# Waits per K block and a new order of ScalarE's turns in a hybrid S5, convolution and SwiGLU layer

**Profile.** The page is one execution under the profiler, slowest core; times in us unless marked ns, Lnnn a source line. Parts: engine busy times, 40 slices in busy tenths (PEclk is TensorE's granted clock), DMA queues, the critical chain, the costliest instruction groups (busy, mean ns, idle before and its releaser), DMA issues.

```text
span 1788.1 us, 26810 instructions; the slowest of 8 cores (1784.5 to 1788.1 us)
## 1 busy us (share of the span) xinstructions
PE 1748.3 (98%) x10024; PEld 866.9 (48%) x10024; DVE 697.5 (39%) x870; ACT 515.3 (29%) x971; POOL 119.6 (7%) x262
## 2 busy tenths in 40 slices
PE   5999999999999999999999999999999999999998
PEld 3687655544444444444444444444444444444443
DVE  4576888988887324428410101010010100101023
ACT  4783665655656320015300000000000000101010
POOL 1000000000000011100000000000000000000000
PEclk9999999999999999999999999999999999999999
DMA  9638444366777759948934446465565423434467
GB/s 234 187 129 161 68 88 81 64 135 122 138 133 152 158 102 195 231 81 240 238 61 83 75 71 108 84 109 88 88 110 86 71 36 74 85 65 82 81 143 237
DMA packets 88382, 213.41 MB, mean 119 GB/s; under 512 B 34432, under 2 KB 35072, under 8 KB 84000
## 3 DMA queue, kind: packets, MB, share of 16 engines
q0 software_dynamic: 31744, 121.71, 41.3%
q1 hardware_dynamic: 52192, 82.73, 15.9%
q10 hardware_dynamic: 4320, 7.24, 1.1%
HBM read 299.67 MB, written 33.62 MB: 186 GB/s over the span
## 4 chain that ended last, share of the span: by engine, by line
PE 91%; DMA 3%; ACT 2%; issue 1%; DVE 1%; POOL 0%; SPq 0%; ACTq 0%; DVEq 0%; POOLq 0%
PE ps L1599 34%; PE ps L1129 21%; PE ps L1606 16%; PE ps L1431 6%; PE ps L1332 3%; PE ps L541 3%; PE ps L535 2%; DMA wus<-w_in 2%; PE ps L1326 2%; PE ps L1298 1%; PE ps L941 1%; DMA xin<-xseq 1%; DMA wfo<-w_ffn_out 1%; PE ps L850 0%; PE ps L1552 0%
## 5 line engine op out<-in xcount | busy, mean ns | idle before, releaser
L1599 PE MATMUL ps<-hN,wf 128*128 128x512 bf16 x2816 | 608.1, 379 | 0.0
L1599 PEld LDWEIGHTS ps<-hN,wf 128*128 128x128 bf16 x2816 | 274.9, 98 | 332.3
L1129 PE MATMUL ps<-hT,wr 128*128 128x512 bf16 (+1 forms) x1920 | 375.9, 351 | 0.0
L1606 PE MATMUL ps<-wfo,agr 128*128 128x512 bf16 x1408 | 304.2, 379 | 0.3 <-DMA wfo<-w_ffn_out 0.3
L1682 DVE TENSOR_TENSOR agr<-ps,sgt 128x512 bf16<-128x512 f32 x88 | 60.7, 691 | 536.7 <-PE ps L1599 530.4
L1129 PEld LDWEIGHTS ps<-hT,wr 128*128 128x128 bf16 x1920 | 179.9, 97 | 167.5 <-issue 0.4
L1606 PEld LDWEIGHTS ps<-wfo,agr 128*128 128x128 bf16 x1408 | 137.5, 98 | 166.8 <-issue 0.7
L1649 ACT ACTIVATE sgt<-ps 128x512 f32<-128x512 f32 x88 | 52.3, 597 | 536.3 <-PE ps L1599 536.3
L1431 PE MATMUL ps<-wo,mgd 128*128 128x512 bf16 x512 | 111.6, 379 | 0.6 <-DVE mgd L1400 0.6
L1691 DVE TENSOR_TENSOR facc<-ps,gp2a 128x512 f32<-128x512 f32 x24 | 16.6, 692 | 212.2 <-ACT sqj L1658 212.2
L1658 ACT ACTIVATE sqj<-ps 128x512 bf16<-128x512 f32 x32 | 19.1, 596 | 267.0 <-PE ps L1606 267.0
(11 more groups left out here) (213 smaller groups left out, 1361.9 us busy)
## 6 DMA issues: line engine op xcount, KB each, us to landing
wf<-w_ffn_in POOLq DMA_DIRECT2D x88, 512.0 KB, 6.0
wr<-w_in POOLq DMA_DIRECT2D x52, 512.0 KB, 7.0
wfo<-w_ffn_out POOLq DMA_DIRECT2D x16, 1408.0 KB, 12.4
xb<-xT SPq DMA_DIRECT2D x16, 512.0 KB, 4.4
yc_d<-keep SPq DMA_DIRECT2D x32, 256.0 KB, 4.5
yr<-yc_d SPq DMA_DIRECT2D x32, 256.0 KB, 12.6
wo<-w_o POOLq DMA_DIRECT2D x16, 512.0 KB, 16.8
xr<-xseq SPq DMA_DIRECT2D x16, 512.0 KB, 9.7
```

Of the source, the lines that this page charges most:

```text
L1129: ins = e.matmul(d_bank(k, name)[:, 0:hi - lo], lhsT=w[:, q, :], rhs=src[:, q, lo:hi], start=q == 0, stop=q == nk - 1)
L1599: ins = e.matmul(k.ps[n % 6][:], lhsT=w[:, q, :], rhs=k.hN[:, q, 512 * blk:512 * blk + 512], start=q == 0, stop=q == 15)
L1606: ins = e.matmul(k.ps[t][:], lhsT=k.agr[:, 11 * kc + q, 128 * t:128 * t + 128], rhs=k.wfo[kc][:, q, :], start=kc == 0 and q == 0, stop=kc ...
```

**Timings so far.**

| | before |
|---|---|
| median of the runs | 1789.36 us |
| lowest run | 1788.87 us |
| profiled execution, its own time | 1789.13 us |
| its span, slowest core | 1788.1 us |
| spans of the eight cores | 1784.5 to 1788.1 us |
| TensorE matmul, busy | 1748.3 us, 98% |
| VectorE, busy | 697.5 us, 39% |
| ScalarE, busy | 515.3 us, 29% |
| GpSimd, busy | 119.6 us, 7% |
| chain that ended last: TensorE | 91% |
| matmul of the up projection (L1332), mean | 379 ns, 256 of them |
| matmul of the output projection (L1431), mean | 379 ns, 512 of them |

**Task.**

```python
h = rms_norm(h_stream, g_mix_pre)
proj = h @ w_in                                        # (B, L, 8192)
u_s, x_c, b_c, c_c, gl_s, gl_c = split(proj)
y_s = gelu(s5_bidirectional(u_s, ...))                 # 64 groups, 64 complex states, two directions
y_s = y_s * sigmoid(y_s @ w_glu + b_glu)
y_s = y_s @ w_s_up                                     # up projection
y_c = (b_c * centred_dwconv3(c_c * x_c)) @ w_c_up
merged = sigmoid(gl_s + gb_s) * y_s + sigmoid(gl_c + gb_c) * y_c
h_stream = h_stream + rms_norm(merged @ w_o, g_mix_post)   # output projection
h = rms_norm(h_stream, g_ffn_pre)                      # second norm
gate, up = split(h @ w_ffn_in)
h_stream = h_stream + rms_norm((silu(gate) * up) @ w_ffn_out, g_ffn_post)
return h_stream[:, N_META:]
```

**Modification.** Three kinds of edits. In the up projection (`pe_m`) TensorE waited once, ahead of its first matmul, for the last block of g3 in the second column block; now each of the eight matmuls of feature block m = 0 waits for the g3 block that it reads, in its own column block. In the output projection (`pe_w`) the wait for feature block 15 of mgd stands ahead of the sixteenth matmul, and one for block 14 ahead of the first. The order in TURNS changes at these places:

- TensorE: the transposes of the second norm's first tile come after 20 blocks of the output projection in place of 19.
- ScalarE, stages P and T: the second copy of Vst for group 2 comes ahead of the fifth table step of that round, and both copies of Vst for group 5 come ahead of five table steps.
- ScalarE, stages S and T: two Xt readouts of group 7 come ahead of a sine table and a readout of the input projection.
- ScalarE and VectorE, stages W, F and G: the copy of the first tile's hN comes later, after steps of the next tile and of the output projection.

```diff
--- before.py
+++ after.py
@@ -1326,9 +1326,9 @@
                 ins = e.matmul(pb[:], lhsT=k.wg[gi][:, q, :], rhs=k.hT[:, q, cs], start=q == 0, stop=q == 15)
         else:
             e.wait_ge(k.sig("d_ws%d" % (m % 5)).sem, k.sig("d_ws%d" % (m % 5)).of(m))
-            if m == 0:
-                e.wait_ge(vM.sem, vM.of("g3", 7, 1))
             for q in range(8):
+                if m == 0:
+                    e.wait_ge(vM.sem, vM.of("g3", q, blk))
                 ins = e.matmul(pb[:], lhsT=k.ws[m % 5][:, q, :], rhs=k.g3[:, q, cs], start=q == 0, stop=q == 7)
         ins.then_inc(pM.up(kind, m, blk), 1)
         yield
@@ -1425,9 +1425,12 @@
         else:
             e.wait_ge(k.sig("vW").sem, k.sig("vW").of(*W_USES[n - 6]))
         if nb == 0:
-            e.wait_ge(k.sig("vM").sem, k.sig("vM").of("mg", 15, t // 4))
+            e.wait_ge(k.sig("vM").sem, k.sig("vM").of("mg", 14, t // 4))
         e.wait_ge(k.sig("d_wo%d" % nb).sem, k.sig("d_wo%d" % nb).of(3))
         for q in range(16):
+            if nb == 0 and q == 15:
+
+                e.wait_ge(k.sig("vM").sem, k.sig("vM").of("mg", 15, t // 4))
             ins = e.matmul(k.ps[n % 6][:], lhsT=k.mgd[:, t, q, :], rhs=k.wo[4 * nb + q // 4][:, q % 4, :], start=q == 0, stop=q == 15)
         ins.then_inc(pW.up(t, nb), 1)
         yield
@@ -2123,14 +2126,14 @@
         "S2 P1 U1 S2 U2 S2 P1 U2 P1 U8 S1 U1 S2 U1 S2 U1 S1 U2 S1 U15 S1 U5 P1 U3 S2 P1 S1 U1 S1 U1 S2 U4 P1 U2 P1 U2 S2 U1 S2 U1 S2 U3 S1 U16 S1 U4 P1 U1 S2 "
         "P1 U1 S2 U1 S2 U2 P1 U1 P1 U2 S1 U1 S2 U1 S2 U1 S1 U1 S1 U11 S1 U3 P1 U2 S2 P1 U1 S2 U1 S2 P1 U1 P1 U4 S2 U1 S2 U1 S2 U1 S1 U11 S1 U3 P1 U3 S2 P1 U1 "
         "S2 U1 S2 P1 U1 P1 U4 S2 U1 S2 U1 S2 U1 S1 U10 S1 U2 P1 U4 S2 P1 S1 U1 S1 U1 S2 P1 U1 P1 U4 S1 U1 S2 U1 S2 U1 S1 U1 S1 P1 U5 P1 U5 S1 U1 S2 U3 S2 P1 U1 "
-        "S2 U2 P1 U4 S2 U1 S2 U1 S2 U1 S1 U8 S1 U18 M64 W19 F2 W3 F2 W1 F2 W3 F2 W1 F2 W3 F2 W2 F2 O3 F2 O301 ",
+        "S2 U2 P1 U4 S2 U1 S2 U1 S2 U1 S1 U8 S1 U18 M64 W20 F2 W2 F2 W1 F2 W3 F2 W1 F2 W3 F2 W2 F2 O3 F2 O301 ",
     "act":
         "N21 U3 N1 U1 N2 U2 N1 P1 N1 U1 N1 U1 N2 U2 Q2 N1 U2 Q2 U1 X1 U1 X1 U2 X1 R1 Q3 X1 U1 Q1 U2 X1 U2 X1 U2 R1 U2 Q1 U2 Q1 U2 Q1 U2 Q1 U1 X2 P1 Q2 P2 X1 R1 "
         "X3 Q2 P1 X1 R1 X3 T5 U11 P4 T4 U2 T4 P1 T2 S2 T1 U1 S2 T1 U1 T1 P1 U1 T4 P1 T1 P1 S8 U2 S8 T9 U5 T4 S1 T1 U1 T4 U1 P2 U1 S2 P1 S2 P5 U3 S3 U1 S4 U1 S9 "
-        "T9 U5 T2 S1 T6 P1 U2 T1 P1 S3 P2 S1 U2 P2 U1 P2 S12 U2 S4 T9 U5 T4 S1 T5 P2 U1 S2 P2 S2 U1 P4 U1 S5 U1 S2 T1 S9 T2 U1 T6 U3 T2 S1 T1 U1 T5 P1 T1 P1 U1 "
-        "S2 P2 S2 P2 U1 P2 U1 S6 U1 S10 T4 U1 T5 U2 T2 U1 T1 S1 T1 U1 T4 P1 T1 P1 U1 S2 P2 S2 P2 U1 P2 U1 S6 U1 S10 T4 U1 T5 U2 T2 U1 S1 T2 P1 T1 U1 T3 P1 T1 "
-        "S3 P2 U1 S1 P4 U1 S2 U1 S5 U1 S9 T4 P1 U1 T4 P1 U1 T1 P2 U2 T1 U1 T1 S1 U1 S2 T1 U1 S2 T1 P2 U1 P2 U1 S1 U1 S3 U1 S7 U1 S5 U4 S2 U5 M1 U4 M24 W16 F1 "
-        "W1 F1 G1 F1 W2 F1 G1 F1 G1 W1 F1 W1 F1 W1 G2 W1 F2 G1 W1 G1 F1 W1 F1 W1 G2 W1 F1 G1 W1 G1 F1 W2 G1 F2 W2 F1 G4 O129 ",
+        "T9 U5 T2 S1 T6 P2 U2 T1 S3 P2 S1 U2 P2 U1 P2 S12 U2 S4 T9 U5 T4 S1 T5 P2 U1 S2 P2 S2 U1 P4 U1 S5 U1 S2 T1 S9 T2 U1 T6 U3 T2 S1 T1 U1 T5 P1 T1 P1 U1 "
+        "S2 P2 S2 P2 U1 P2 U1 S6 U1 S10 T4 U1 T5 U2 T2 U1 T1 S1 T1 U1 P2 T5 U1 S2 P2 S2 P2 U1 P2 U1 S6 U1 S10 T4 U1 T5 U2 T2 U1 S1 T2 P1 T1 U1 T3 P1 T1 "
+        "S3 P2 U1 S1 P4 U1 S2 U1 S5 U1 S9 T4 P1 U1 T4 P1 U1 T1 P2 U2 T1 U1 T1 S1 U1 S4 T1 U1 T1 P2 U1 P2 U1 S1 U1 S3 U1 S7 U1 S5 U4 S2 U5 M1 U4 M24 W16 F1 "
+        "W1 F1 G1 F1 W2 G2 W1 F2 F1 W1 F1 W1 G2 W1 F2 G1 W1 G1 F1 W1 F1 W1 G2 W1 F1 G1 W1 G1 F1 W2 G1 F2 W2 F1 G4 O129 ",
     "dve":
         "Q1 N25 P2 N3 P1 N1 Q1 N1 Q1 N2 Q2 N1 Q5 U1 Q1 U1 Q7 U1 Q1 U1 Q1 U1 P1 U1 P1 U1 P1 U1 P2 U1 P1 U1 P2 U1 Q1 U2 Q1 U1 P1 U1 Q1 U1 Q1 P1 U1 Q1 U1 P2 U1 Q1 "
         "U1 P1 U1 P1 U1 P1 U1 P1 U1 P1 U1 P2 U1 T1 U1 P1 U1 P1 U1 P1 U1 P1 U1 P2 U1 P1 U1 P1 U1 P4 U2 T1 U3 K1 U1 T1 U1 T1 S3 K1 S2 U1 K2 U1 S2 U1 S1 T1 U1 S1 "
@@ -2139,7 +2142,7 @@
         "S1 T1 U1 S1 P1 U1 S1 U1 S1 U2 T1 P2 T1 P2 U1 P2 S2 P1 U1 S1 K2 S1 K1 S1 U1 K1 S2 P1 S1 P1 U1 S2 T1 S1 U1 S1 U1 S1 T1 S1 U1 S1 P1 S1 P1 U1 T1 S2 P3 U1 "
         "P2 T1 P1 U1 P2 S2 K2 S1 U1 K2 S2 P1 U1 S2 P1 S1 U1 S2 T1 S1 U1 S2 U1 S2 T1 U1 S1 P1 T1 P1 S2 U1 P3 U1 P1 T1 P2 U1 P2 S2 K2 S1 U1 K2 S2 P1 U1 S2 P1 S1 "
         "U1 S2 T1 S1 U1 S2 U1 S2 T1 U1 S1 P1 S2 T1 P1 U1 P4 U1 P1 T1 P3 U1 S1 K2 S1 K1 S1 U1 K1 S2 P1 S1 U1 S1 P1 S1 P1 U1 S2 T1 S1 U1 S2 T1 S2 P1 S1 P1 S2 T1 "
-        "P3 S2 K2 S2 K2 S14 M80 W15 F1 W1 F3 G1 W1 G1 F2 G2 F2 W2 F1 G1 F2 G1 W2 F2 G2 W1 G2 F2 G1 F1 W1 F2 W1 G2 W1 F2 G2 W1 G2 F1 G1 W1 F1 G1 W1 F1 G1 F2 G1 "
+        "P3 S2 K2 S2 K2 S14 M80 W15 F1 W1 F3 G1 W1 G1 F2 G2 W2 F2 G1 F1 F2 G1 W2 F2 G2 W1 G2 F2 G1 F1 W1 F2 W1 G2 W1 F2 G2 W1 G2 F1 G1 W1 F1 G1 W1 F1 G1 F2 G1 "
         "W2 F2 W1 F1 G1 W1 G6 O154 ",
     "pool":
         "E6 W8 D63 M1 D1 M1 D1 M1 D1 M1 D2 M26 O104 ",
```

**Forecast.** TensorE was taken to bound the kernel nearly everywhere, so only its closed idle time counts: 1.7 + 0.6 + 0.8 + 1.4 = 4.5 us. From 1789.36 us that gave 1784.9 us, range 1783.0 to 1787.6.

**Effect.** The kernel needs nearly the same time, 0.19% less.

The changed kernel takes 1786.49 us (median) where the kernel before takes 1790.13 us in the runs beside it: 3.64 us less, a ratio of 0.9981 with a 95% interval of 0.9974 to 0.9987. It is faster by a fifth of a per cent. Five of the 22 executions of each kernel fell in a slower state of the chip, and the ratio and its interval are taken from the other 17 of each.

What follows compares the result with a forecast made beforehand.

Steps and rivals of the forecast that it cites:

- What bounds it: Nearly whole kernel: TensorE, busy 98% of the span, chain of waits through it 91%; only its closed idle time is gained.
- The up projection, forecast 1.7 us: First up projection: waiting per K block in its own half starts matmuls against blocks made earlier, winning all 1.7 us.
- The output projection, forecast 0.6 us: First output projection: fifteen matmuls can go ahead of the wait for the last merged block, winning 0.6 us.
- The scan stage, forecast 1.4 us: Scan: moved Vst copy (0.61 us) and Xt readouts (1.04 us) end waits; counted 1.4, as in-order ScalarE can now stand.
- The second norm, forecast 0.8 us won: Second norm's first transposes: one more output block ahead, over 3 us long, covers their 0.8 us wait.
- Nothing to give it back later: After the norm: TensorE hardly waits, so nothing of the 4.5 us sum is lost again.
- The way to a slower kernel that the prediction named: ScalarE stands at copies moved too early, delaying others; waits between matmuls cost issue time: some 6 us lost, 1791 us.

**Why the prediction was right in its time and wrong in two steps.**

**The main cause.** The kernel became faster because three places at which TensorE stood idle closed: 1.9 us ahead of the up projection, 1.6 us in the scan stage, 0.8 us ahead of the output projection. A fourth place, the second norm, became 0.4 us longer. 1.9 + 1.6 + 0.8 - 0.4 = 3.9 us on an undisturbed core (one without a late load or a low clock), against 3.64 us measured in the medians (1790.13 to 1786.49 us). The parts were also measured one by one. With the two moved waits alone the first and third stretch, with ScalarE's new order in the scan alone the second, and with the norm's old order put back the fourth came out the same to 0.1 us on undisturbed cores.

**What bounds it.** The prediction argued that TensorE is busy for 98% of the span and that only its own idle time can be won. That held: between the stages touched nothing moved (49.0 us from the last Vst to the first GLU matmul in both kernels), and the feed-forward part took 608.7 us in both. The Trainium skill, in "Perfetto Trace Analysis", section "Optimization Strategy", says to look for gaps on the engine that bounds a stretch and for the semaphore that each one waits on; the traces agree with it as far as which gaps counted.

**The up projection, forecast 1.7 us, measured 1.9.** TensorE waited for the last of the eight blocks of g3, the GLU's result that the up projection reads, and that wait went whole. The first matmuls need blocks made earlier, and by the time TensorE has come to the eighth block of the second half, VectorE has made it. With the two waits alone changed, this stretch was 28.0 us on all eight cores against 29.9, so per-block waits between matmuls cost nothing visible. The row of the wait said 1.73 us, and the other 0.2 us can be read off the kernel before (core 3):

```profile
655.62 5.56 PE L1298 MATMUL ps<-gT,wgl 128*128 128x512 bf16 x25
662.91 4.26 PE L1332 MATMUL ps<-g,ws 128*128 128x512 bf16 x19 [1.73 <-DVE g L1370]
```

The idle time is counted from the end of the last matmul, 379 ns behind its start, while the 25 matmuls in 5.56 us start some 216 ns apart. The next one could have started 0.16 us before that end, so a wait behind such matmuls costs its row and 0.16 us more.

**The output projection, forecast 0.6 us, measured 0.8** for the stretch that leads to it (83.6 to 82.8 us). Fifteen matmuls cover the last block of mgd, the merged activations that VectorE makes. The row says 0.61 us on six of eight cores, and the same 0.16 us come on top. On the other two the wait was 1.3 us, and it is gone there too.

**The scan stage, forecast 1.4 us, measured 1.6.** Of the two waits named, 0.61 us for a copy of the matrix Vst and 1.04 us for a readout of its products (Xt), both went, and 0.26 us came back as a wait on the copies of another matrix (Mst). These lines are of core 3, first TensorE in the kernel before, then ScalarE and TensorE in the changed one:

```profile
567.70 0.68 PE L941 MATMUL ps<-Ub,Vst 128*64 128x129 bf16 x8 [1.05 <-ACT Xt L981]
```

```profile
564.20 0.85 ACT L981 ACTIVATE Xt<-ps,sm 128x260 f32<-128x260 f32 x2 [0.64 <-PE ps L941]
566.52 0.42 PE L941 MATMUL ps<-Ub,Vst 128*64 128x129 bf16 x8
570.76 0.62 PE L850 MATMUL ps<-M,Wt 64*128 64x128 bf16 x16 [0.26 <-ACT Mst L811]
```

The loss that was forecast is there: ScalarE stood 0.64 us at a readout moved up, whose product was not done. But counted from the first Vst matmul its Mst copies end only 0.2 us later, while TensorE comes to them 1.9 us sooner, so the new wait is mostly TensorE's own earlier arrival. What the sum lacked is the time right behind the wait of 1.05 us: the eight matmuls there took 0.68 us and take 0.42 us now. With ScalarE's new order alone the stage took 404.5 to 404.7 us against 406.2.

**The second norm, forecast 0.8 us won, measured 0.4 us lost. This is the first step that failed.** The prediction said that one more output block ahead of the first tile's transposes covers the wait, and stopped there. The wait did go at the first tile, and a wait of 1.22 us came at the second, whose transposes still stand after 22 output blocks. These are ScalarE and VectorE on core 3, first of the kernel before, then of the changed kernel. L1488 and L1491 are the square root for a tile's first statistic, L1532 and L1535 make xg, a tile's normed rows that the transposes read, L1486 copies transposed rows (hN) out of PSUM, and L1527 is a tile's residual:

```profile
817.56 0.19 ACT L1488 ACTIVATE sg<-sg 128x1 f32<-128x1 f32 x1
```

```profile
820.69 2.35 DVE L1532 SCALAR_TENSOR_TENSOR xg<-os,sg,gfpre 128x2048 bf16<-128x2048 f32 x1
```

```profile
814.98 1.00 ACT L1486 COPY hN<-ps 128x1024 bf16<-128x1024 bf16 x1
815.87 0.21 ACT L1491 ACTIVATE sg<-sg 128x1 f32<-128x1 f32 x1
```

```profile
814.18 0.15 DVE L1516 TENSOR_REDUCE sg<-ssq 128x1 f32<-128x4 f32 x1
...
816.59 2.48 DVE L1527 SCALAR_TENSOR_TENSOR os<-os,sg,xr 128x1024 f32<-128x1024 f32 x2 [0.24 <-DVE sg L1519]
818.99 2.35 DVE L1535 SCALAR_TENSOR_TENSOR xg<-os,sg,gfpre 128x2048 bf16<-128x2048 f32 x1
```

TensorE had done 19 output blocks at 812.33 us in the kernel before and at 808.96 us in the changed one (the first tile's transposes at 812.41, less one block of 3.45 us). Counted from there, tile 2's square root starts at 5.23 us before and at 6.91 us after, and tile 1's xg is done at 10.71 us before and at 12.38 us after, 1.7 us later both times. In ScalarE's new order the square root stands behind a readout of 0.60 us and the copy of the first tile's hN. The sum that the root reads was made at 814.33 us, and the root started at 815.87 us. The copy itself waited for nothing, as the transposes that it reads had begun at 812.41 us and taken 1.06 us; so it was its place in the order that held the root. The residual of tile 2 waits for that root, and on VectorE tile 1's xg stands behind the residual. So the new order that came with the move and freed TensorE at one tile delayed, through two other engines, the rows for the next. In the kernel before that tile had 1.35 us of room; now TensorE arrives 0.65 us sooner and the rows come 1.67 us later, which leaves TensorE 0.97 us short before the signal between the engines is counted. Two runs bear on this. With only the norm's old order put back, on all three engines, the stretch from the first output to the first feed-forward matmul fell from 118.1 to 117.7 us on all eight cores. With tile 1's xg put ahead of tile 2's residual, the second tile's wait vanished, which shows that it hung on the place behind the residual, but the third tile then waited 1.55 us and the stretch rose to 118.5 us: the order has too little room to be mended by this swap. That the root was late by its place on ScalarE is read from the trace; no run moved it alone. The Trainium skill, in "TensorE: Matmul & The Clock Gate", section "Architectural detail: the array is 16× 32×32, not 1× 128×128", calls the queues of ScalarE and VectorE strictly first in, first out; the traces agree, with a square root of 0.2 us held behind a readout of 0.60 us and a copy of 1.00 us.

**Nothing to give it back later. This is the second step that failed.** The prediction counted on TensorE hardly waiting again behind the places touched. Six kernels with the moved waits were profiled: the changed one, the one with these waits alone, and four that differ from the changed one in an order. On 24 of their 48 cores TensorE stands 0.2 to 1.5 us, some 50 us behind the first up matmul, for one block of the up projection's weights. In the changed kernel it is three cores of eight, with 0.2, 0.4 and 0.6 us; this is core 3:

```profile
712.26 3.61 PE L1332 MATMUL ps<-g,ws 128*128 128x512 bf16 x16 [0.40 <-DMA ws<-w_s_up]
```

In the two kernels with the old waits none of 16 cores has it. TensorE comes to this block 1.9 us sooner in its own stage, and the load does not always; that this is the cause is argued from the counts, as no run moved the load.

**The sum.** 4.5 us were forecast, the stretches add up to 3.9 us and the medians to 3.64 us. The time forecast, 1784.9 us, was 1.6 us under the 1786.49 us measured and within the range of 1783.0 to 1787.6 us; half of that distance is there because the kernel before took 1790.13 us in the runs beside the changed one and not 1789.36 us. That it came so near was partly luck: the norm's 0.8 us with the wrong sign, 1.2 us in all, were half made up by three terms that were each 0.2 us too small. The way to a slower kernel that the prediction named, ScalarE standing at work moved up too early, took part in a wait of 0.26 us and did not cost 6.

**What the total can and cannot show.** The kernels with a part of the change alone (the moved waits, the scan's order, all but the norm) gave ratios of 0.9996, 0.9998 and 0.9997 with intervals of 0.0012 to 0.0015 either way, which decide nothing, while their stage lengths decide it to 0.1 us. The metric is the slowest of eight cores, and single cores lose 1.5 to 7 us by late loads and a low clock. That the whole change shows in the total (0.9981, interval 0.9974 to 0.9987) rests on its 22 runs beside 22 of the kernel before, against 10 or 11 of each kernel with a part of it.

**What to carry to other kernels.**

Where one engine is busy for 98% of the span, add up its own waits one by one; a move that closes one is worth what the row says only if the next thing that this engine will wait for still has room. Before changing an order, follow it on the other engines, step by step, as far as the next two waits of the bounding engine, and look also at the loads that it will now come to sooner. When effects are a tenth of a per cent, compare stage lengths core by core and not the slowest core's total.

**What the hardware showed that was not expected.**

A wait of TensorE just under 2 us can cost nearly as much again behind it. In the kernel before, all eight cores wait 1.85 us for Vst at about 406 us; on three of them the granted clock is low behind it, and they take 407.8 to 408.0 us for the scan where the other five take 406.2 to 406.3. Core 4 (low) and core 3 (not) of the kernel before, 2 us each behind the wait, with the granted clock in the third column from the end:

```profile
410.00:412.00 2.00, 2.00 (x12) 0.69 (x11) 1.00 (x2) 0.30 (x1) 0.00 (x0) 0.50 0.66 200
```

```profile
409.00:411.00 2.00, 2.00 (x17) 0.93 (x16) 1.47 (x3) 0.85 (x2) 0.00 (x0) 1.00 0.73 201
```

0.50 is the lower of TensorE's two levels, 1.2 GHz of 2.4. With this wait at 1.85 us, 12 of 48 core executions (six kernels) had a low clock behind it. With the copies moved so that only a wait of 0.29 us was left, none of 8 had it; with the wait lengthened to 2.43 us, 6 of 8 had it, and the two that kept their clock took 405.3 us for the scan against 406.5 to 406.9. So it is the wait at this place that brings the clock down, and which core is hit changes from one execution to the next. The length of a wait does not decide it alone: the wait of 1.7 us ahead of the up projection never did so in the 16 core executions that have it. What else differs between the two places was not tried. The Trainium skill, in "TensorE: Matmul & The Clock Gate", section "What's actually happening", describes a monitor that sets the clock by how busy the engine has lately been and whose observation runs freely, without starting anew with the kernel; equal waits with unequal outcomes on eight cores agree with that. The change removed none of this at 1.85 us, and in its profile no core happened to be hit there; that absence is chance and not part of the gain.
